# Five PSUM banks instead of four for the projection tiles, one instead of two for the transposes

**Profile.** How to read it: one execution, slowest core, us unless ns; L and a number is a source line. 1 busy time by engine, 2 the same in 40 slices (tenths; PEclk the granted TensorE clock), 3 DMA queues, 4 the chain that set the end, 5 groups by cost and what they waited for, 6 DMA issues and landing times.

```text
span 1424.3 us, 26200 instructions; the slowest of 8 cores (1413.5 to 1424.3 us)
## 1 busy us (share of the span) xinstructions
PE 1227.8 (86%) x8730; PEld 638.2 (45%) x8888; DVE 492.5 (35%) x916; ACT 737.2 (52%) x1341; POOL 244.8 (17%) x294
## 2 busy tenths in 40 slices
PE   2878888888987767999787787898999999999998
PEld 1344444444443444444454554454444444444443
DVE  6535445445543333442111111364312411411420
ACT  3545645655555977777799999533301301310310
POOL 4152151151160301254220000032000000000000
PEclk9998999999998999999999999999999999999999
DMA  9973973864669840343699314289611011002001
GB/s 196 175 116 87 153 102 96 156 94 109 75 82 158 255 94 24 106 137 105 133 147 178 86 44 132 88 231 232 101 60 60 0 45 74 1 30 89 1 30 59
DMA packets 106755, 147.54 MB, mean 104 GB/s; under 512 B 35389, under 2 KB 79421, under 8 KB 105856
## 3 DMA queue, kind: packets, MB, share of 16 engines
q1 hardware_dynamic: 77296, 104.90, 32.9%
q0 software_dynamic: 29328, 40.96, 16.3%
HBM read 126.00 MB, written 45.89 MB: 121 GB/s over the span
## 4 chain that ended last, share of the span: by engine, by line
PE 67%; ACT 14%; issue 7%; DVE 4%; SPq 3%; DMA 2%; POOL 1%; ACTq 0%; DVEq 0%; another core or an unknown queue 0%; POOLq 0%
PE pp L974 16%; PE pp L984 15%; ACT arena L1113 9%; PE pp L884 5%; PE pp L954 4%; PE pp L735 4%; PE pp L721 4%; PE pp L897 3%; PE pp L743 3%; PE pp L857 2%; PE pp L807 2%; PE pp L862 2%; PE pp L925 2%; PE pp L702 1%; PE pp L710 1%
## 5 line engine op out<-in xcount | busy, mean ns | idle before, releaser
L1113 ACT ACTIVATE arena<-pp,arena 128x1024 bf16<-128x1024 f32 (+7 forms) x384 | 294.3, 924 | 22.1 <-PE pp L884 14.6
L1139 ACT ACTIVATE arena<-pp 128x512 f32<-128x512 f32 x128 | 76.4, 597 | 316.1 <-PE pp L974 314.4
L974 PE MATMUL pp<-arena 128*128 128x512 bf16 x1003 | 223.1, 382 | 1.1
L984 PE MATMUL pp<-arena 128*128 128x512 bf16 x1004 | 220.6, 379 | 1.1
L884 PE MATMUL pp<-arena 128*128 128x512 bf16 (+3 forms) x587 | 170.9, 355 | 53.8 <-ACT arena L1113 37.9
L974 PEld LDWEIGHTS pp<-arena 128*128 128x128 bf16 x1024 | 100.8, 98 | 122.5 <-issue 3.3
L984 PEld LDWEIGHTS pp<-arena 128*128 128x128 bf16 x1024 | 100.2, 98 | 120.8
L925 PE MATMUL pp<-arena 128*128 128x65 bf16 x2176 | 132.7, 196 | 19.1 <-DVE arena L1370 6.3
L925 PEld LDWEIGHTS pp<-arena 128*128 128x128 bf16 x2176 | 114.6, 99 | 73.1 <-issue 23.4
L1411 DVE TENSOR_TENSOR arena<-arena 128x512 bf16<-128x512 f32 x128 | 88.7, 693 | 137.3 <-ACT arena L1139 137.3
L721 PE MATMUL pp<-arena 128*128 128x512 bf16 x368 | 92.5, 395 | 13.6 <-DVE arena L1243 6.3
(11 more groups left out here) (159 smaller groups left out, 1470.1 us busy)
## 6 DMA issues: line engine op xcount, KB each, us to landing
arena<-xr SPq DMA_DIRECT2D x48, 512.0 KB, 9.2
arena<-w_ff POOLq DMA_DIRECT2D x16, 1024.0 KB, 26.2
h_d<-arena SPq DMA_DIRECT2D x16, 512.0 KB, 8.9
arena<-h_d SPq DMA_DIRECT2D x16, 512.0 KB, 3.6
out<-arena SPq DMA_DIRECT2D x16, 512.0 KB, 2.6
vf_d<-arena SPq DMA_DIRECT2D x128, 32.5 KB
va_d<-arena SPq DMA_DIRECT2D x8, 520.0 KB
vb_d<-arena SPq DMA_DIRECT2D x8, 520.0 KB, 15.8
```

Of the source, the lines that this page charges most:

```text
L974: mm = e.matmul(ps[b], lhsT=W13[:, kk, f * 128:(f + 1) * 128], rhs=hnT4[:, c, kk, :], start=(kk == 0), stop=(kk == 7))
L984: mm = e.matmul(ps[b], lhsT=hid3[:, f, j * 128:(j + 1) * 128], rhs=w2_rows(f)[:, half * 512:(half + 1) * 512], start=(f == 0), stop=(f == 31))
L1113: e.activation(out=pf[:, i0 * 128:1024], in_=pairs[p][:, i0 * 128:1024], func=AF.Exp, scale=rkB3[:, n, h:h + 1]).then_inc(e_done, 1)
L1139: e.activation(out=rl[n % 2], in_=ps[b], func=AF.Relu).then_inc(free[b], 1)
```

**Starting point.**

- time before, median of 3 runs: 1423.91 us (1423.12 to 1428.98)
- profiled execution: its time / span of its slowest core: 1425.9 / 1424.3 us
- busy over the span: PE / ACT / DVE / POOL: 86% / 52% / 35% / 17%
- span of the eight cores: 1413.5 to 1424.3 us

**Computes.**

```python
def reference(x, positions, ...):            # x: (4, 4096, 1024) float32
    xn = rms_norm(h, norm_mix_g)
    qa, ka, va, c_q, c_kv, k_rope = jnp.split(xn @ w_in, cuts, axis=-1)   # 512 512 512 768 256 32
    qa, ka = rms_norm(qa per head of 64), rms_norm(ka per head of 64)
    out_a = dilated_attention(qa, ka, va, rel_bias)      # 8 heads, windows 128/1, 512/4, 2048/16
    qb = rms_norm(c_q, cq_norm_g) @ w_uq                 # 8 heads of 96
    k_nope, vb = split(rms_norm(c_kv, ckv_norm_g) @ w_ukv)
    qb, kb = rms_norm(qb), rms_norm(concat(k_nope, k_rope))   # then rotary on the last 32
    out_b = causal_block_attention(qb, kb, vb)
    h = h + concat(out_a, out_b) @ w_o
    h = h + relu(rms_norm(h, norm_ffn_g) @ w_ff1) ** 2 @ w_ff2
```

**Modification.** The projection tiles (pj, ck, kb, va, vb, cq, qb, tt) go in turn over banks 0 to 4, and the transposes tr, ctr and qtr all take bank 5. The rotary-key transpose krt takes a turn in the ring of the projection tiles. The order of the steps is the same. The later stages keep the old rings (`PB`, `TB`).

```diff
 PB = (0, 1, 2, 3)
 TB = (4, 5)
+PP = (0, 1, 2, 3, 4)
+TP = (5,)
...
         def tr(j):
-            b, u = O.ring("T", TB)
+            b, u = O.ring("T", TP)
             O.add("tr", 4 * s + j, b, u)
...
     def normed(tag, s, t):
-        b, u = O.ring("P", PB)
+        b, u = O.ring("P", PP)
...
     def ctr(s):
-        b, u = O.ring("T", TB)
+        b, u = O.ring("T", TP)
         O.add("ctr", s, b, u)
-        b, u = O.ring("T", TB)
+        b, u = O.ring("P", PP)
         O.add("krt", s, b, u)
...
     def qb(M, j):
         w = 4 * M + j
-        b1, u1 = O.ring("P", PB)
-        b2, u2 = O.ring("P", PB)
+        b1, u1 = O.ring("P", PP)
+        b2, u2 = O.ring("P", PP)
         O.add("qb", M, j, b1, u1, b2, u2)
 
         def turn_over():
-            b, u = O.ring("T", TB)
+            b, u = O.ring("T", TP)
             O.add("qtr", M, j, b, u)
```

**Forecast.** The prediction took TensorE's work and many short waits to bound the projection stage, the first 440 us or so. Savings of 9 + 7 + 2 = 18 us, less a third, left about 12 us: 1412 us, range 1403 to 1422.

**Effect.** About level: a run takes 0.43% less time than it did.

The changed kernel takes 1416.04 us (median of 11 runs, 1414.46 to 1436.92) against 1423.12 us for the kernel before (median of 11). The ratio is 0.9957, with a 95% interval of 0.9945 to 0.9969: 0.43% faster, 4 to 8 us. The profiled execution took 1416.12 us. A few executions of every kernel, here the one of 1436.92 us, run longer while the cores of one die or both show a lower granted clock, and the ratios leave them out.

What follows compares the result with a forecast made beforehand.

Steps and rivals of the forecast that it cites:

- the likeliest case: Whole kernel: faster by over 0.5%, given a chance of 0.72; within 0.5% had 0.23, slower 0.05.
- The waits that go: TensorE's waits for VectorE's late projection bank, 28.5 us in all: 9 + 7 + 2 = 18 us come off.
- What of it reaches the end: Projection stage, above all near its end: a third taken off the 18 us, so about 12 us reach the end.
- the store queue: Named with ScalarE and VectorE chains as the limit taking over, above all near the stage's end; together a third off.
- The single transpose bank: Projection stage transposes: costs little, evictions take 1.22, 0.68 and twice 0.47 us, transposes mostly two or more slots apart.
- The rotary-key transpose in the projection ring: It takes a ring turn, so latent-query tiles behind it still meet the same late banks: their 3.2 us stays.
- The way to the other side: Most of 60-odd transposes wait about 0.7 us more for the one eviction while VectorE is behind: 1430 us; slower had 0.05.

**Why the prediction had the direction and the mechanism, and too large a gain.**

The forecast was 1412 us, 12 us less than before; measured are 1416.04 us, 7.1 us less by the medians and 0.43% by the ratio. The time lies in the forecast range, but the likeliest case, a gain of over 0.5%, did not come.

**The main cause.** The fifth projection bank takes away most of TensorE's waits for the bank that VectorE frees late, with its last pass over a normalised tile, and that alone makes the kernel faster: with the transposes on a single bank and the projection tiles still on four, the kernel took 1424.89 us against 1425.11 us (ratio 1.0000, 0.9985 to 1.0015). Most of the removed waiting turned into other waiting, because a round of VectorE and ScalarE through their fixed orders sets nearly the same pace in the query part: 5.20 us from Ln to Ln after, 5.48 us before. In it ScalarE's Ln and Exp of a normalised tile stand behind its small Ln and Exp of the query norm, and those wait for VectorE's reduction, which waits behind VectorE's last pass of the tile before. With ScalarE's small pair alone moved one slot later, the changed kernel took 1398.37 us against 1424.12 us (ratio 0.9814), and the kernel before with the same edit took 1416.03 us (0.9933). So the change of banks is worth 1.2% once that round is open, and 0.43% while it is closed. Of the 1.2%, 7.6 us lie in the second to fourth query parts, where TensorE's waits fall from 11.2 to 4.5 us. Another 4.9 us lie at the start, where the wait for the query weights is 1.4 us instead of 5.5 us, and 5.4 us in the groups between, at nearly the same waits and with less time at the lower level of TensorE's clock, 1.2 GHz (15.6 us instead of 19.5 us; all means of the cores).

**The waits that go: right.** The sum was 18 us off the waits for the late bank; they fell from 28.5 to 10.9 us, by 17.6 us. In front of the query up-projection 9.9 us became 1.8 us, in front of the latent projection 11.2 us became 3.6 us, and the 3.2 us in front of the latent-query tiles stayed (2.9 us). The 4.2 us before the key and query projections and the bias tables went too, for which the sum had 2 us.

**What of it reaches the end: wrong, and this is the step that failed.** A third, 6 us, was taken off for chains of ScalarE and VectorE and the store queue, without a row for its size; some 10 of the 17.6 us did not arrive. Most of the saving in the query parts went: TensorE now waits 11.0 us before the query transpose for VectorE's normalised query (1.8 us in the same line before), and the second to fourth query parts became only 0.6 to 1.0 us shorter.

The size could have been read from the trace before, one step back in the queues. VectorE's reduction and the small Ln that waits for it, on core 1 of the kernel before and then of the changed kernel (start us, us, what):

```profile
402.80 0.94 DVE L1283 TENSOR_REDUCE arena<-arena 128x8 f32<-128x768 f32 x1
...
404.17 0.20 ACT L1091 ACTIVATE arena<-arena 128x8 f32<-128x8 f32 x1
```

```profile
396.63 0.94 DVE L1285 TENSOR_REDUCE arena<-arena 128x8 f32<-128x768 f32 x1
...
397.72 0.21 ACT L1093 ACTIVATE arena<-arena 128x8 f32<-128x8 f32 x1 [0.83 <-DVE arena L1285]
```

Before, the small Ln starts 0.43 us after the reduction has ended; after, where it waits for the reduction, 0.15 us after. From the start of a large Ln to the end of the reduction it is 4.6 us in both kernels (399.12 to 403.74 us and 392.96 to 397.57 us). So the round had only 0.43 - 0.15 = 0.28 us to give, and 5.48 - 0.28 is the 5.20 us that was measured. Over the four query tiles of a part that is 1.1 us, and the second to fourth parts gained 0.6 to 1.0 us; the bank waits that went in front of the query up-projection and the latent projection are 3.9 us a part (8.1 + 7.6 us in four parts). (The forecast read the round before as 5.45 us; its rows give 5.48 us.)

The store queue was not what took it. At the end of the stage VectorE does wait for a store, but it did so before:

```profile
DVE arena L1267 <- DMA ka_d<-arena: 10.6, 2, 10.4
```

This is the changed kernel from 405 to 447 us; the kernel before has 10.1 us there. TensorE's wait behind it is 6.5 us before and 6.6 us after. From the start of attention on, the two take 969.9 and 969.5 us.

**The single transpose bank: right that it costs little, and not foreseen where.** It costs nothing in the running stage. At the start, where four row transposes come one behind the other while VectorE builds tables, they wait 6.8 us for evictions that two banks had hidden, and the first group ends 2.4 us later. That does not reach the end, and no step of the forecast said so, which makes it luck: TensorE then waits less for the query weights (3.8 us on average over the cores before, 0.9 us after) and spends less of the first query part at the low clock (granted clock 0.91 before, 0.98 after), so the first query part is 6.7 us shorter, 6.2 us of it with the single transpose bank alone. When the first transposes alternated between two banks again, the first group ended 3.6 us earlier, the wait for the weights grew to 9.1 us on average and the kernel was no faster (ratio 0.9974 against 0.9957).

**The rotary-key transpose in the projection ring: half right.** The tiles behind it were as said, but the transpose itself now meets late banks, 2.6 us in four waits, which the sum left out.

**The way to the other side**, 0.7 us for each transpose and 1430 us, did not happen. Its price did not fit its time either: 56 transposes take the single bank, and 0.7 us for each is 39 us, against the 18 us from 1412 to 1430 us.

The Trainium skill ("PSUM — Partial Sum Buffer", section "Engine vs sequencer instructions") says that the queues of ScalarE, VectorE and GpSimd are strictly first in, first out. The trace agrees: on core 1 of the changed kernel TensorE's sum for the normalised tile was done at 396.51 us, and the Ln that reads it started at 398.16 us, right behind the small pair (397.72 and 398.02 us), which had waited for the reduction.

**What to carry to other kernels.**

A wait count says what one more buffer takes away from an engine's waits, not what the kernel wins: before adding the sum up, follow the operation that frees the late buffer back through the queue of its own engine, and ask what its predecessor there waits for. The slack in front of that predecessor is what the buffer can win there (here 0.28 us of each round of 5.48 us). If two engines pass work back and forth in fixed orders, the time of that round is the floor, and moving one small operation behind an independent one can be worth more than the buffer (here 0.67% against 0.43%, and 1.86% both together). Move only the half of a step that blocks: with the reduction moved along, the round closed in another place and the gain was gone.

**What the runs showed that was not expected.**

The reordering and the bank together gave more than the sum of both (1.86% against 0.67% + 0.43%), because each alone left the other round in place, 5.20 us with five banks and 5.04 us with four, where TensorE's work is 3.89 us. Part of the surplus is the clock: in the groups outside the query parts TensorE spent 25.1 us at its low level in the changed kernel and 15.6 us with both edits, at the same waits.

With a faster start a weight load landed later: the first query matmul of the normalised tiles went from 82.5 to 87.1 us (means of the cores) when the first group ended 3.6 us earlier, and the granted clock in the ten us around it was 0.62 (core 0) where the changed kernel had 0.83 (core 1). What delays the load was not tried.
